# A hybrid decoder layer: the convolution runs one head ahead of the recurrence, and the down bias leaves the expert loop

### What is the reference?

```python
# SEQ 512 (+16 meta tokens), D 1024, 8 heads of 128, 32 experts, top 4, all float32
def mixer_block(u, ...):
    zc_v, zc_g, zq, zf, zi, zg, ga, gb = split(u @ w_in)       # 8 groups of 1024 columns
    a = zc_v * sigmoid(zc_g)                                   # per channel from here
    a = causal_depthwise_conv(a, 31 taps) + b_dw
    a = silu(layernorm(a, ln_g, ln_b))                         # over all 1024 channels
    a = a @ w_conv_out + b_conv_out
    r = hgrn2_branch(zq, zf, zi, zg) @ w_rnn_out               # per head: gated recurrence
    return (sigmoid(ga) * a + sigmoid(gb) * r) @ w_o

def moe_block(u, ...):
    top_val, top_idx = top_k(u @ w_router + b_router, 4)
    gates = softmax(top_val)
    # each chosen expert e, with its gate g:
    #   gate, up = split(x @ w_gu[e] + b_gu[e]); hdn = (clip(up) + 1) * swish-like(min(gate, 7))
    #   y += g * (hdn @ w_dn[e] + b_dn[e])
```

### Which lines change?

Head 0 now starts with two extra units, the convolution's gate and value of head 0 (`FIRST_UNITS`), and every head makes the convolution's input for the head after it. So the convolution of head h+1 runs beside the recurrence of head h. The last head has six units only. Its recurrence has no taps beside it, but the LayerNorm: the mean is taken before stage 1, the sums of squares before stage 6, and the centring stands between the recurrence's VectorE steps. The VectorE and ScalarE order of the output tiles 4 to 7 changes with it. Four buffers move. The down bias is no longer added for each expert; the gates are written into a table of tokens by experts after the loop, turned, and multiplied with the biases, in the PSUM banks in which the chosen rows are combined.

```diff
 # TensorE, heads
-            for u in range(1, NU):
-                z_unit(0, u)
-            with pe.Fori(1, HEADS) as h:
+            z_unit(1, 1, FIRST_UNITS[1])
+            for u in range(NU):
+                head_unit(0, u)
+            with pe.Fori(1, HEADS - 1) as h:
                 stage(h - 1, 0)
                 for u in range(NU):
-                    z_unit(h, u)
+                    head_unit(h, u)
...
+            stage(HEADS - 2, 0)
+            for p in range(len(LAST_UNITS)):
+                last_unit(p)
+                if p < 3:
+                    stage(HEADS - 2, p + 1)
+                if p in (4, 5):
+                    stage(HEADS - 2, p + 1)
 # TensorE, after the heads
             stage(HEADS - 1, 0)
+            pe.wait_ge(sem("conv_step"), STEPS * HEADS)
+            pe.wait_ge(sem("z_out_act"), 5 * HEADS - 2)
+            for k in range(KD):
+                last = mm(ps[:, 3, :], lhsT=ones_d[:], rhs=conv[:, k * SEQ:(k + 1) * SEQ],
+                          start=k == 0, stop=k == KD - 1)
+            last.then_inc(sem("mean_done"), 1)
             stage(HEADS - 1, 1)
             output_tile(0, 0, r_hi, r_lo, before)
...
             stage(HEADS - 1, 5)
+            for c in range(2):
+                pe.wait_ge(sem("ln_squared"), c + 1)
+                for k in range(4 * c, 4 * c + 4):
+                    last = mm(HB[0], lhsT=ones_d[:], rhs=sq_ln[:, k, :], start=k == 0, stop=k == KD - 1)
+            last.then_inc(sem("var_done"), 1)
             stage(HEADS - 1, 6)
             output_tile(0, 3, r_hi, r_lo, before)
             for j in range(4):
                 output_tile(0, j, r_hi, r_lo, [KD - 1])
-
-            pe.wait_ge(sem("conv_step"), STEPS * HEADS)
-            pe.wait_ge(sem("r_ready"), HEADS)
-            for k in range(KD):
-                last = mm(HB[0], lhsT=ones_d[:], rhs=conv[:, k * SEQ:(k + 1) * SEQ],
...
             for j in range(4, KD):
                 output_tile(0, j, r_hi, r_lo, all_k)
-                if j == 5:
-                    for c in range(2):
...
 # VectorE, last head
-            conv_taps(g, 0, 6)
+            centred(0)
             take_scores(g, 2, (0, 1), 0)
             take_scores(g, 3, (2, 3), 1)
+            centred(1)
             states(g)
-            conv_taps(g, 6, 12)
             take_scores(g, 4, (4, 5), 0)
             take_scores(g, 5, (6,), 1)
-            conv_taps(g, 12, 22)
             finish(g)
             low(r_lo, r_fm, r_hi, "r_hi_ready", KD - 1, "r_lo_ready")
-            conv_taps(g, 22, STEPS)
 # VectorE, the loop over k of LayerNorm's scaling
-                if k in (0, 2):
-                    rnn_out(6 + k // 2)
+                if k in (2, 5):
+                    rnn_out(4 + k // 3)
             low(act_lo, conv, act_hi, "act_hi_ready", KD - 1, "act_lo_ready")
+            rnn_out(6)
+            rnn_out(7)
+            wo_low(0)
 # TensorE, experts
             def down(n, unit0, s0):
-                pe.wait_ge(sem("seld_ready"), n + 1)
                 pe.wait_ge(sem("hlo_ready"), n + 1)
                 pe.wait_ge(sem("y_ready"), n)
-                for j in range(2):
-                    mm(ps[0:SLOTS, 4 + j, :], lhsT=sel_d[:, 0:SLOTS], rhs=b_hl[:, (4 + j) * 512:(5 + j) * 512],
-                       start=True, stop=False)
 # TensorE, end
+            def gated_bias(i):
+
+                for j in range(2):
+                    mm(ps[:, 2 * (i % 2) + j, :], lhsT=by_expert_t[0:2 * E, i * P:(i + 1) * P],
+                       rhs=b_hl[0:2 * E, (4 + j) * 512:(5 + j) * 512].bitcast(F32), start=True, stop=False)
+
+            pe.wait_ge(sem("by_expert_t"), 1)
+            gated_bias(0)
+            gated_bias(1)
             pe.wait_ge(sem("gate_diag"), 1)
             for i in range(NT):
-                pe.wait_ge(*y4_landed[i][0])
                 if i >= 2:
                     pe.wait_ge(sem("combine_step"), 2 * (i - 2) + 1)
+                    gated_bias(i)
+                pe.wait_ge(*y4_landed[i][0])
```

More of the change, by code:

```diff
@@ L57 @@
 NU = len(UNITS)
+FIRST_UNITS = (G_CG, G_CV)
+NF = len(FIRST_UNITS)
+LAST_UNITS = (G_I, G_F, G_Q, G_GA, G_GB, G_OG)
+LAST_N = NF + (HEADS - 1) * NU
 MW = 4
@@ L321, in load_mixer, with columns @@
                 sp.dma_start(wm[s % MW][:], src).then_inc(w_landed[s % MW], 16)
-            for u in range(NU):
-                load_mixer(u, u, w_in_d[:, :, UNITS[u] * D:UNITS[u] * D + P])
-                if u == 0:
+            def columns(g, h):
+                first = (g * D + P if g in FIRST_UNITS else g * D) + h * P
+                return w_in_d[:, :, first:first + P] if isinstance(h, int) else w_in_d[:, :, ds(first, P)]
+            for n in range(NF):
+                load_mixer(n, n, columns(FIRST_UNITS[n], -1))
+                if n == 0:
                     load_x(2)
                     load_x(3)
-                if u == MW - 1:
+            for u in range(NU):
+                load_mixer(NF + u, NF + u, columns(UNITS[u], 0))
+                if u == MW - NF - 1:
                     sp.dma_start(wr[:], w_router[0].rearrange("(k p) e -> p k e", p=P)).then_inc(sem("consts_landed"), 16)
@@ L332, in _ @@
                                  allow_slow_non_contiguous=True).then_inc(sem("consts_landed"), 16)
-            with sp.Fori(1, HEADS) as h:
+            with sp.Fori(1, HEADS - 1) as h:
                 for u in range(NU):
-                    load_mixer(h * NU + u, u, w_in_d[:, :, ds(UNITS[u] * D + h * P, P)])
+                    load_mixer(h * NU + (NF + u), NF + u, columns(UNITS[u], h))
+            for p in range(len(LAST_UNITS)):
+                load_mixer(LAST_N + p, LAST_N + p, columns(LAST_UNITS[p], HEADS - 1))
             def load_unit(n, slot, src):
@@ L566, in _, with z_unit @@
             ALL = (G_F, G_I, G_CG, G_CV)
[L568 to L577, removed]
+            def z_unit(n, s, g, freed=None):
+                if freed is not None:
+                    pe.wait_ge(sem(freed[0]), freed[1])
+                pe.wait_ge(sem("mixer_lo"), n + 1)
+                if g in ALL:
+                    parts = [(Z[s % 2][:, c, 0:HALF], slice(c * HALF, (c + 1) * HALF)) for c in range(2)]
                 else:
-                    parts = [(Z[u % 2][:, 0, :], slice(META, TOK))]
+                    parts = [(Z[s % 2][:, 0, :], slice(META, TOK))]
                 for k in range(KD):
@@ L582, in z_unit @@
                         for bank, tok in parts:
-                            last = mm(bank, lhsT=w[u % MW][:, k, :], rhs=t[:, k, tok],
+                            last = mm(bank, lhsT=w[s % MW][:, k, :], rhs=t[:, k, tok],
                                       start=k == 0 and w is wm_hi and t is u_hi,
@@ L586, in z_unit, with head_unit, last_unit @@
                 last.then_inc(sem("unit_done"), 1)
+            def head_unit(h, u):
+                a, d = 5 * h + 1, 3 * h + 1
+                freed = (("z_out_act", a), ("z_out_dve", d), ("z_out_act", a + 1), ("z_out_act", a + 2),
+                         ("z_out_dve", d + 1), ("z_out_act", a + 3), ("z_out_dve", d + 2), ("z_out_act", a + 4))[u]
+                z_unit(h * NU + (NF + u), NF + u, UNITS[u], freed)
+            def last_unit(p):
+                a, d = 5 * (HEADS - 1) + 1, 3 * (HEADS - 1) + 1
+                freed = (("z_out_act", a), ("z_out_dve", d), ("z_out_act", a + 1), ("z_out_act", a + 2),
+                         ("z_out_dve", d + 1), ("z_out_act", a + 3))[p]
+                z_unit(LAST_N + p, LAST_N + p, LAST_UNITS[p], freed)
             def scores(g, n, bank, signal):
@@ L843, in turn_x, with three @@
                 last.then_inc(sem("x_turned"), 1)
-            def three(out, k, s, c0, hi, lo, stop):
+            def three(out, k, s, c0, hi, lo, stop, start=False):
                 w = slice(c0, c0 + 512)
-                mm(out, lhsT=hi[:, k, 0:SLOTS], rhs=w_hi[:, s % SPL, w], start=False, stop=False)
+                mm(out, lhsT=hi[:, k, 0:SLOTS], rhs=w_hi[:, s % SPL, w], start=start, stop=False)
                 mm(out, lhsT=hi[:, k, 0:SLOTS], rhs=w_lo[s % RAW][:, w], start=False, stop=False)
@@ L879, in down @@
                             last = three(ps[0:SLOTS, 4 + j, :], 2 * v + k, s0 + v,
-                                         k * D + j * 512, ht_hi, ht_lo, v == DN_U - 1 and k == 1)
+                                         k * D + j * 512, ht_hi, ht_lo, v == DN_U - 1 and k == 1,
+                                         start=v == 0 and k == 0)
                     last.then_inc(sem("unit_used"), 1)
@@ L918, in _ @@
             more_passes(pe, experts)
+            pe.wait_ge(sem("by_expert"), 1)
+            for i in range(NT):
+                last = tr(ps[0:2 * E, 6, i * P:(i + 1) * P], by_expert[:, i, :])
+            last.then_inc(sem("by_expert_turned"), 1)
+            def gated_bias(i):
[5 more added lines that the diff above has]
+            gated_bias(1)
             pe.wait_ge(sem("gate_diag"), 1)
             for i in range(NT):
```

(160 more changed lines are left out.)

100 lines of the change are left out of this document (53 added, 47 removed).

### What did one profiled run look like?

The page is one execution under the profiler, slowest core; times in us unless marked ns, Lnnn a source line. Parts: engine busy times, 40 slices in busy tenths (PEclk is TensorE's granted clock), DMA queues, the critical chain, the costliest instruction groups (busy, mean ns, idle before and its releaser), DMA issues.

```text
span 1888.3 us, 26892 instructions
## 1 busy us (share of the span) xinstructions
PE 1806.1 (96%) x9236; PEld 1384.2 (73%) x9236; DVE 1590.9 (84%) x1528; ACT 1160.4 (61%) x892; POOL 205.8 (11%) x167
## 2 busy tenths in 40 slices
PE   7999999999889979999999999999999999999993
PEld 6998999898668856777777777777777777777761
DVE  4698988898876478999899989989989999989964
ACT  5454455554343166777777777777777777777751
POOL 2000000000000010111211211211211211111000
PEclk9999999999999979999999999999999999999997
DMA  4222222222233089999999999999999999999935
GB/s 131 79 79 78 67 77 67 78 78 87 73 119 123 36 335 383 373 371 354 360 381 355 365 368 356 364 375 358 367 361 365 370 365 370 363 367 370 354 112 240
DMA packets 170093, 485.00 MB, mean 257 GB/s; under 512 B 13207, under 2 KB 95127, under 8 KB 136462
## 3 DMA queue, kind: packets, MB, share of 16 engines
q1 hardware_dynamic: 162318, 465.71, 67.4%
q0 software_dynamic: 7744, 18.89, 3.0%
HBM read 476.17 MB, written 16.78 MB: 261 GB/s over the span
## 4 chain that ended last, share of the span: by engine, by line
PE 92%; DVE 3%; ACT 2%; DMA 1%; issue 1%; SPq 0%; POOLq 0%; POOL 0%; ACTq 0%; DVEq 0%
PE ps L583 19%; PE ps L848 19%; PE ps L850 19%; PE ps L849 19%; PE ps L697 3%; PE ps L541 3%; PE ps L597 2%; PE ps L858 2%; DMA chosen_outputs<-y_rows 1%; PE ps L873 1%; PE ps L754 1%; PE ps L756 1%; PE ps L755 1%; PE ps L720 0%; PE ps L649 0%
## 5 line engine op out<-in xcount | busy, mean ns | idle before, releaser
L1662 DVE TENSOR_TENSOR weights_lo<-raw_weights,weights_hi 128x2048 fp32r<-128x2048 f32 x384 | 870.8, 2287 | 109.7 <-ACT weights_hi L1137 108.8
L1137 ACT ACTIVATE weights_hi<-raw_weights 128x2048 fp32r<-128x2048 f32 x384 | 736.4, 1918 | 286.0 <-PE ps L850 286.0
L848 PE MATMUL ps<-weights_hi,expert_rows_t_hi 128*96 128x512 f32 x1024 | 404.3, 395 | 0.0
L850 PE MATMUL ps<-weights_hi,expert_rows_t_lo 128*96 128x512 f32 x1024 | 402.1, 393 | 0.0
L849 PE MATMUL ps<-weights_lo,expert_rows_t_hi 128*96 128x512 f32 x1024 | 402.1, 393 | 0.0
L850 PEld LDWEIGHTS ps<-weights_hi,expert_rows_t_lo 128*96 128x96 f32 x1024 | 165.7, 162 | 71.0
L849 PEld LDWEIGHTS ps<-weights_lo,expert_rows_t_hi 128*96 128x96 f32 x1024 | 165.9, 162 | 68.8
L848 PEld LDWEIGHTS ps<-weights_hi,expert_rows_t_hi 128*96 128x96 f32 x1024 | 165.9, 162 | 68.8
L583 PE MATMUL ps<-u_hi,mixer_weights_hi 128*128 128x264 f32 (+1 forms) x752 | 207.2, 329 | 0.0
L583 PE MATMUL ps<-u_lo,mixer_weights_hi 128*128 128x264 f32 (+1 forms) x752 | 202.0, 322 | 0.0
L583 PE MATMUL ps<-u_hi,mixer_weights_lo 128*128 128x264 f32 (+1 forms) x752 | 201.6, 322 | 0.0
(11 more groups left out here) (273 smaller groups left out, 2152.8 us busy)
## 6 DMA issues: line engine op xcount, KB each, us to landing
raw_weights<-in_w_gate_up_dram SPq DMA_DIRECT2D x256, 1024.0 KB, 7.1
raw_weights<-in_w_down_dram SPq DMA_DIRECT2D x128, 1024.0 KB, 7.3
mixer_weights<-in_w_in_dram SPq DMA_DIRECT2D x64, 512.0 KB, 4.0
mixer_weights<-in_w_rnn_out_dram SPq DMA_DIRECT2D x8, 512.0 KB, 3.6
w_o_half<-in_w_o_dram SPq DMA_DIRECT2D x2, 2048.0 KB, 8.9
mixer_weights<-in_w_conv_out_dram SPq DMA_DIRECT2D x8, 512.0 KB, 3.6
chosen_outputs<-y_rows SPq DMA_DIRECT2D x4, 1024.0 KB, 12.9
chosen_outputs<-y_rows SPq DMA_DIRECT2D x2, 2048.0 KB, 14.2
```

Source lines behind the costliest of these rows:

```text
L848: mm(out, lhsT=hi[:, k, 0:SLOTS], rhs=w_hi[:, s % SPL, w], start=False, stop=False)
L850: return mm(out, lhsT=lo[:, k, 0:SLOTS], rhs=w_hi[:, s % SPL, w], start=False, stop=stop)
L1137: A(w_hi[:, s % SPL, :], raw[s % RAW][:], ACT.Copy).then_inc(sem("hi_done"), 1)
L1662: TT(w_lo[s % RAW][:], raw[s % RAW][:], w_hi[:, s % SPL, :].bitcast(F32), ALU.subtract).then_inc(sem("lo_done"), 1)
```

### What were the times without the change?

| stretch, us | what runs | PE busy us | granted clock | GB/s |
|---|---|---|---|---|
| 40 to 100 | units of head 0 | 60.00 | 1.00 | 80 |
| 100 to 500 | heads 1 to 7, recurrence of head 7 | 392.98 | 0.99 | 75 |
| 500 to 530 | end of head 7, mean of LayerNorm | 24.73 | 0.94 | 71 |
| 530 to 560 | output tiles, LayerNorm | 27.81 | 1.00 | 91 |
| 560 to 590 | output tiles | 27.16 | 0.94 | 204 |
| 700 to 740 | first expert | 35.70 | 0.91 | 403 |
| 740 to 1000 | expert loop | 260.00 | 1.00 | 364 |
| 1300 to 1800 | expert loop | 500.00 | 1.00 | 365 |
| 1850 to 1888 | combining | 17.85 | 0.77 | 281 |

### What was predicted before the run?

TensorE was taken to set the pace in heads, output tiles and expert loop. From 1893.2 us: 14.5 off for the loop, 1.5 on at the end, 7 off in the mixer, giving 1873 us, between 1863 and 1884.

### What happened to the run time?

Run time stayed within half a per cent, down by 0.37%.

| | before | after |
|---|---|---|
| time, median (lowest to highest), us | 1891.36 (1888.61 to 1894.11), 6 runs | 1883.69 (1881.72 to 1887.15), 6 runs |
| profiled span, us | 1888.3 | 1880.0 |
| output tiles end, us of the span | 606.3 | 613.8 |
| first expert matmul to last expert output | 1158.1 | 1142.4 |

The ratio is 0.9963, 95% interval 0.9948 to 0.9977: faster by 7.7 us by the medians, where 20 us was forecast (1893.2 to 1873). The two parts of the change went opposite ways. The experts gained 15.7 us (680.84 to 1838.93 before, 689.20 to 1831.57 after); the mixer lost 7.5 us up to the end of its output tiles. The stretch between the tiles and the first expert became 0.9 us longer, and the tail behind the last expert 1.0 us shorter.

What follows compares the result with a forecast made beforehand.

Steps and rivals of the forecast that it cites:

- The bias in the loop: Expert loop: taking out the down bias's 64 matmuls, 15.1 us of the chain, shortens it by 14.5 us.
- The strongest way to the other side: Weights come no faster, loop returns nothing, longer last head and recurrence outweigh the tail: about 1900 us; slower given 0.02.
- The 403 GB/s: Loop weight loads: about 370 GB/s needed instead of 365; the same queues were said to move 403 before the loop.
- The work put at the end: Kernel end: bias work lies in the 16.89 us row read-back; only the last token tile's bias delays, about 1.5 us on.
- net about 7 us off: Mixer: same number of units, later last head and recurrence, shorter tail before the last output tile; about 7 us saved.
- The first term: Last head and recurrence: head ends some 4 us later; recurrence, with centring and sums replacing 22 taps, perhaps 5 to 9 later.
- some 4 us later: Last head: six units (about 45 us of TensorE) against about 48 us of VectorE work, so VectorE-bound, ending 4 us later.
- room was forecast for its taps: Head 0: VectorE was said to have room for its 21 us of taps.
- The second term: Tail from the last recurrence row's split to the last output tile: 95 us become about 80, without taps, mean and variance between.

### Why was the prediction right in the loop and wrong in the mixer?

The main cause of the measured 7.7 us: the down bias left the expert loop, which is worth 15.7 us there, and the rearranged mixer gave 7.5 us of it back. With the bias part alone the kernel took 1874.8 us against 1883.7 for the whole change.

**The bias in the loop: right.** Forecast 14.5 us off, for 64 matmuls that take 15.1 us of the chain. Measured 15.7 us in the changed kernel, where each expert takes 35.38 us instead of 35.84; the six kernels with the bias out of the loop took 1141.5 to 1144.4 us for their experts against 1158.1, so the size is known to about 1.5 us. TensorE set the pace of the loop before and after: ScalarE's idle time there still ends with TensorE each time, and the transfers went from 363 to 371 GB/s between 1100 and 1200 us. The strongest way to the other side that the forecast named, weights that cannot come faster, did not happen. (The 403 GB/s that it took as moved before the loop belong to the first expert, 700 to 740 us.)

**The work put at the end: mis-sized, wrong sign.** Forecast 1.5 us on; measured 1 us off, 48.4 us from the last expert's output instead of 49.4. The bias products do add 1.9 us between the combining matmuls, but those themselves fell from 5.30 to 3.70 us for eight, at a granted clock of 1.00 instead of 0.83. The bias products of the third tile of tokens now stand in the wait before them. That they are what raised the clock is likely and was not tested. The Trainium skill, "TensorE: Matmul & The Clock Gate", section "What's actually happening", has the array's clock gated down when TensorE has been idle and released by activity, which agrees with these two clocks.

**The mixer, "net about 7 us off": wrong, 7.5 us on.** This is the step that failed, in two of its terms: the time of the last recurrence, and the tail behind it. The forecast took 15 us off the tail and so left about 8 us for the last recurrence. Measured were 7.7 us off the tail and 15.2 us on the last recurrence; each term missed by about 7 us.

The first term was the start and end of the last recurrence. The forecast had a last head "some 4 us later" and its recurrence 5 to 9 us later. Its last row came 15.2 us later (524.25 instead of 509.04). Head 0 grew by 14.8 us: 11.7 for the two extra units and 3.1 more, though room was forecast for its taps. TensorE waited 2.8 us there, for a product that VectorE takes behind those taps. The last head has the same 11.7 us of units less, and VectorE bounds it, as forecast: its taps end at 479.3 us, after TensorE has stood for 7.6. Then TensorE makes the mean for 9.7 us ahead of the recurrence's first products. With the sums put back behind the recurrence, these products came 49.8 us after those of the head before, against 54.5 in the kernel before and 56.5 in the whole change. So of the 14.8 us that head 0 cost, the last head gave 4.7 back, and the mean took 6.7 again. From there to the last row it took 34.8 us instead of 36.4: the taps are gone from it, and the sums of squares, 6.9 us of TensorE, have come in.

Two runs show what binds there. With the last 11 taps left out (7.3 us of VectorE) the stretch from the first products of head 6's recurrence, the last head but one, to the end of the output tiles shortened by 3.7 us: VectorE's taps bind the last head by that much, and ScalarE's exponentials lie right beneath. With the sums put back behind the recurrence, its last row came 6 us sooner and the tail took 6 us longer; that kernel took 1883.4 us, the same as the whole change. The sums are 16.6 us of TensorE, and in either place about 6 us of them count.

The second term was the tail. The forecast said 95 us would become about 80; 87.4 came (from the end of the last row's split at 526.4 to 613.8). The forecast read the order of the tiles and of LayerNorm, and passed over the moved buffers. LayerNorm's squares took the place that the first half of `w_o` had, so its 2 MB load, which went out at 468.5 us in the kernel before, now goes out after the last recurrence, at 527.9 us and ahead of three blocks of `w_rnn_out` that the next tiles need. Those landed after 10.1 us instead of 5.6, VectorE stood 5.45 us for one of them, and LayerNorm's scaling began at 545.8 us. With that load moved behind the blocks and nothing else, the scaling began at 539.6 us, the tiles ended 6.6 us sooner after those products of head 6, and the kernel took 1878.9 us; the tail was then 81 us (527.3 to 608.2), close to the forecast's 80. So the order of the tail was read rightly, and the load's place is what the term left out.

A plain slip of the sum stands beside these: 15 us off the tail, 4 us for the last head and 5 to 9 for the recurrence make 2 to 6 us off, not 7, unless the 4 are inside the 5 to 9. The forecast did not say which. Even on top of each other they make 9 to 13 us, below the measured 15.2.

The measured 1883.7 us lies just inside the forecast's range (1863 to 1884). That does not bear the forecast out, since the mixer went the other way.

What stays open: with the load out of the way the kernel takes 1878.9 us, 4 us above the bias part alone. In the traces the tiles end only 0.6 us apart (608.2 and 607.6 us of the span). Of the 3.0 us between the two spans, the rest lies in routing and the loop (75.7 and 1144.4 us here, 75.0 and 1142.8 there), where the two kernels are alike; no run isolates it, and the intervals of the two ratios overlap. So even with the load mended, no run shows that the rearranged mixer gains anything.

### What carries over to other kernels?

When work leaves one end of a pipeline and enters the other, cost both ends by the engine that binds there: here 11.7 us of TensorE's work came to a head that TensorE bounds, where it cost 14.8 us, and left one that VectorE and ScalarE bound, which gave 4.7 us back. Treat every moved buffer as a moved load: find the new earliest moment of the transfer, and what is queued behind it then. Where an engine sets the pace without a gap, as TensorE does in the expert loop, count its instructions at their step in the chain; that estimate held to about 1 us in 15.

### What did the runs show of the hardware that was not expected?

A 2 MB load issued just ahead of three loads of 512 KB, all by the same engine, came with nearly twice the time of the small ones: 10.1 us to landing instead of 5.4 with the large one issued behind them, whose own landing went from 8.9 to 12.2. The Trainium skill, "DMA: Bandwidth & Descriptors", section "Queues, rings and completion order", says that each DMA engine consumes the descriptors of one ring in ring order; the landings agree with that.

TensorE's pace after a short wait, in its timeline in the run without the last taps; the starts are 0.43 us apart, then 0.23:

```profile
486.17 0.68 PE L730 MATMUL ps<-rnn_hi,mixer_weights_hi 128*128 128x512 f32 x1 [4.27 <-DVE rnn_lo L1523]
486.64 0.63 PE L730 MATMUL ps<-rnn_lo,mixer_weights_hi 128*128 128x512 f32 x1
487.07 0.63 PE L730 MATMUL ps<-rnn_hi,mixer_weights_lo 128*128 128x512 f32 x1
...
489.89 0.40 PE L730 MATMUL ps<-rnn_hi,mixer_weights_hi 128*128 128x512 f32 x1
490.12 0.40 PE L730 MATMUL ps<-rnn_lo,mixer_weights_hi 128*128 128x512 f32 x1
```

After 4.27 us of standing, eight steps of 512 columns ran at the half clock, 1.2 GHz (granted clock 0.51 from 486.2 to 489.6 us), and the later ones at 2.4 GHz: about 1.6 us lost beside the wait. The sixteen matmuls of the mean show the same. In this run they follow TensorE's other work without a wait and take 7.13 us, at a granted clock of 1.00:

```profile
473.43 7.13 PE L741 MATMUL ps<-conv_out_fm,ones_over_d 128*128 128x512 f32 x16
```

In the whole change they come after 7.6 us of standing and take 9.72 us, at 0.73. From 540 to 580 us the granted clock was 0.96 before, 0.87 in the whole change and 0.96 with the load of `w_o` later, so the wait for the blocks also cost clock.
